# Third token projection block with the high and low halves of the weights side by side

## What was changed

The third block has 128 columns in the same slot that holds 256 for the others. Its high halves and low halves are put side by side for each k, `[high | low]`, in `w_high`. Per k, one matmul with the high tokens then has 256 moving columns (high by high to columns 0 to 127 of the bank, high by low to columns 128 to 255), and one with the low tokens has 128 columns and adds to columns 128 to 255. The evacuation adds the two halves of the bank. The mask, subtraction and copy of this block's weights go to strided places.

```diff
+        def w_sides(w):
+            return w[:, 0:2 * KD * P].rearrange("p (k c) -> p k c", k=KD)
...
                     dst = bank[5 + t % 2][:, 0:nw]
+                    if nw == P:
+                        sides, both = w_sides(w_high[n % 2]), bank[5 + t % 2]
+                        for k in range(KD):
+                            pe.matmul(both[:, 0:2 * P], h_high[:, k, tok], sides[:, k, :], start=k == 0, stop=False)
+                            ins = pe.matmul(both[:, P:2 * P], h_low[:, k, tok], sides[:, k, 0:P], start=False, stop=k == KD - 1)
+                        finish(ins, "token", b, tc)
+                        return
                     for k in range(KD):
                         at = slice(k * nw, (k + 1) * nw)
                         pe.matmul(dst, h_high[:, k, tok], w_high[n % 2][:, at], start=k == 0, stop=False)
...
+                def split_high_sides(n, par_):
+                    act.wait_ge(w_lowered, n + (l * SPLITS + 1))
+                    act.activation(w_sides(w_high[par_])[:, :, 0:P], w_sides(w_part[par_])[:, :, 0:P], ACT.Copy).then_inc(w_split, 1)
...
-                        split_high(BLOCKS_PROJ - 1, (BLOCKS_PROJ - 1) % 2, block_words(BLOCKS_PROJ - 1))
+                        split_high_sides(BLOCKS_PROJ - 1, (BLOCKS_PROJ - 1) % 2)
...
+                    if n == BLOCKS_PROJ - 1:
+                        lone = ring[n % RING][:, 0:KD * P].rearrange("p (k c) -> p k c", k=KD)
+                        part_ = w_sides(w_part[n % 2])[:, :, 0:P]
+                        dve.tensor_scalar(part_.bitcast(I32), lone.bitcast(I32), HIGH_BITS, None, ALU.bitwise_and).then_inc(w_masked, 1)
+                        dve.wait_ge(w_masked, l * SPLITS + (n + 1))
+                        dve.tensor_tensor(w_sides(w_high[n % 2])[:, :, P:2 * P], lone, part_, ALU.subtract).then_inc(w_lowered, 1)
+                        return
...
-                    dve.tensor_copy(vt[:, tc, b * 256:b * 256 + nw], bank[5 + (b * NQ + tc) % 2][:, 0:nw]).then_inc(token_out, 1)
+                    src = bank[5 + (b * NQ + tc) % 2]
+                    if nw == P:
+                        dve.tensor_reduce(vt[:, tc, b * 256:b * 256 + nw], src[:, 0:2 * P].rearrange("p (s c) -> p c s", s=2), AX_X, ALU.add)\
+                           .then_inc(token_out, 1)
+                    else:
+                        dve.tensor_copy(vt[:, tc, b * 256:b * 256 + nw], src[:, 0:nw]).then_inc(token_out, 1)
```

## The computation

```python
D_MODEL, SEQ, DEPTH = 1024, 512, 2
CH_HEADS, CH_HD = 4, 64
for l in range(DEPTH):
    proj = rms_norm(x, attn_norm[l]) @ w_in[l]
    h_mla, h_diff, h_ch = jnp.split(proj, [IN_MLA, IN_MLA + IN_DIFF], axis=-1)
    ...
# values of diff attention: 6 heads x 64 = 384 columns of h_diff
# values of chunk attention: 4 heads x 64 = 256 columns of h_ch
```

## The kernel as it stood

| | us |
|---|---|
| median of 3 runs | 2121.39 |
| lowest, highest | 2120.76, 2121.4 |
| span of the profiled execution, first to last instruction | 2119.3 |
| TensorE (PE) matmul, busy in that span | 1947.5 (92%) |
| VectorE (DVE) busy | 1280.3 (60%) |
| ScalarE (ACT) busy | 753.5 (36%) |
| GpSimd (POOL) busy | 784.6 (37%) |

### Profiler output for the unedited kernel

The page is one execution under the profiler, slowest core; times in us unless marked ns, Lnnn a source line. Parts: engine busy times, 40 slices in busy tenths (PEclk is TensorE's granted clock), DMA queues, the critical chain, the costliest instruction groups (busy, mean ns, idle before and its releaser), DMA issues.

```text
span 2119.3 us, 25838 instructions
## 1 busy us (share of the span) xinstructions
PE 1947.5 (92%) x8890; PEld 1358.8 (64%) x8891; DVE 1280.3 (60%) x2046; ACT 753.5 (36%) x1282; POOL 784.6 (37%) x1237
## 2 busy tenths in 40 slices
PE   7998899999999998988999999799999897987875
PEld 5873467888887884466888888567665476332332
DVE  7567667678745547467668854789937774111113
ACT  4256724334322346643334432312144631110010
POOL 0325766676401004766667610165612011111100
PEclk9999999999999999999999999999999997999998
DMA  4210122233224211122333232233222154899984
GB/s 161 90 63 24 58 90 101 108 109 119 92 96 143 95 58 41 56 81 83 109 119 109 91 105 102 104 109 126 101 79 80 70 209 188 353 423 422 424 372 180
DMA packets 44698, 293.71 MB, mean 139 GB/s; under 512 B 8188, under 2 KB 8444, under 8 KB 21424
## 3 DMA queue, kind: packets, MB, share of 16 engines
q1 hardware_dynamic: 32544, 253.30, 31.6%
q0 software_dynamic: 11040, 27.46, 3.5%
q10 hardware_dynamic: 1008, 11.53, 1.3%
HBM read 279.50 MB, written 25.17 MB: 144 GB/s over the span
## 4 chain that ended last, share of the span: by engine, by line
PE 77%; DVE 9%; DMA 7%; ACT 3%; issue 2%; POOL 0%; SPq 0%; ACTq 0%; DVEq 0%; POOLq 0%
PE bank L893 11%; PE bank L895 11%; PE bank L894 11%; DMA experts<-in_experts 6%; PE bank L1382 4%; PE bank L1106 3%; PE bank L1108 3%; PE bank L1107 3%; PE bank L1028 2%; PE bank L1042 2%; PE bank L1411 2%; PE bank L1137 2%; PE bank L1138 2%; PE bank L1139 2%; PE bank L1003 1%
## 5 line engine op out<-in xcount | busy, mean ns | idle before, releaser
L893 PE MATMUL bank<-h_high,w_high 128*128 128x512 f32 x1040 | 409.2, 393 | 17.1 <-ACT h_high L1749 12.5
L894 PE MATMUL bank<-h_low,w_high 128*128 128x512 f32 x1040 | 406.4, 391 | 0.0
L895 PE MATMUL bank<-h_high,w_low 128*128 128x512 f32 x1040 | 406.4, 391 | 0.0
L1637 ACT ACTIVATE w_high<-extra 128x2048 fp32r<-128x2048 f32 (+2 forms) x97 | 169.7, 1750 | 285.4 <-DVE w_low L2144 285.3
L2141 DVE TENSOR_SCALAR extra<-ring 128x2048 int32<-128x2048 int32 (+2 forms) x97 | 111.9, 1153 | 210.8 <-PE bank L895 114.9
L893 PEld LDWEIGHTS bank<-h_high,w_high 128*128 128x128 f32 x1040 | 196.4, 189 | 64.6 <-ACT w_high L1637 14.1
L894 PEld LDWEIGHTS bank<-h_low,w_high 128*128 128x128 f32 x1040 | 196.3, 189 | 41.1 <-issue 0.7
L895 PEld LDWEIGHTS bank<-h_high,w_low 128*128 128x128 f32 x1040 | 196.2, 189 | 41.3
L2144 DVE TENSOR_TENSOR w_low<-ring,extra 128x2048 fp32r<-128x2048 f32 (+2 forms) x97 | 204.7, 2111 | 3.3
L1382 PE MATMUL bank<-experts,rstd 128*64 128x512 f32 x496 | 142.7, 659 | 29.7 <-DMA experts<-in_experts 22.1
L1382 PEld LDWEIGHTS bank<-experts,rstd 128*64 128x64 f32 x496 | 46.3, 151 | 122.7 <-issue 121.6
(11 more groups left out here) (546 smaller groups left out, 4244.5 us busy)
## 6 DMA issues: line engine op xcount, KB each, us to landing
experts<-in_experts SPq DMA_DIRECT2D x29, 2048.0 KB, 31.1
ring<-in_w_ffn_in SPq DMA_DIRECT2D x44, 1024.0 KB, 4.8
experts<-in_experts SPq DMA_DIRECT2D x30, 1024.0 KB, 28.0
ring<-in_w_ffn_out SPq DMA_DIRECT2D x32, 704.0 KB, 4.0
ring<-in_w_feature SPq DMA_DIRECT2D x14, 1024.0 KB, 4.8
last_slot<-in_experts SPq DMA_DIRECT2D x5, 2048.0 KB, 30.7
ring<-in_w_rest SPq DMA_DIRECT2D x9, 1024.0 KB, 4.9
ring<-in_w_out SPq DMA_DIRECT2D x8, 1024.0 KB, 4.8
```

Source lines behind the costliest of these rows:

```text
L893: pe.matmul(dst, high[:, at], h_high[:, k, :], start=p == 0, stop=False)
L894: pe.matmul(dst, high[:, at], h_low[:, k, :], start=False, stop=False)
L895: return pe.matmul(dst, low[:, at], h_high[:, k, :], start=False, stop=p == KD - 1)
L1637: act.activation(w_high[par_][:, lo:words], w_part[par_][:, lo:words], ACT.Copy).then_inc(w_split, 1)
```

## Measured

About level: a run takes 0.36% less time than it did.

The changed kernel takes 2114.71 us (median of 5 runs, 2113.09 to 2115.94) beside 2121.4 us before (2120.76 to 2123.74): 6.69 us less, a ratio of 0.9964 with a 95% interval of 0.9952 to 0.9976. The interval stands for 5.1 to 10.2 us. The forecast was 2115.1 us, between 2113.3 and 2118.3.

The account below looks back on a forecast made before the run. TensorE was taken to bound the third block's token tiles: eight tiles saving 0.85 us each give 6.8 us, less some 0.5 us for uncovered waits, so 2121.4 - 6.3 = 2115.1 us, between 2113.3 and 2118.3.

Parts of the forecast that it names:

- the pace of the token tiles: Third block's token tiles in the attention: TensorE sets the pace, busy 13.50 of 13.50 us; VectorE's evacuations wait for it.
- 0.85 us a tile: Third block's token tiles: each costs 1.86 us instead of 2.71, so eight tiles save 6.8 us.
- The forecast price of the wide and narrow pair: Matmuls in the third block's tiles: 0.12 us for 256 columns plus 0.113 for 128, eight times a tile.
- ahead of no immediate matmul: VectorE's evacuation of each tile: its added 0.13 us falls on an idling engine, with no matmul immediately behind it.
- waits that the shorter tiles uncover: Attention around the third block's tiles: some 0.5 us in all taken off the saving.
- The strongest way to the other side: Tiles only fill time while scores and transposes await the softmax chain; nearly all saving returned, 2122.4 us; no separate chance.
- slightly longer at most: Third block's weight split: same number of words in strided pieces; a slightly longer split should stay hidden before the first tile.

## Looking back

### Why the prediction was right

**What bounds the stretch.** The forecast took TensorE as the pace of the token tiles, because it was busy 13.50 of 13.50 us while VectorE was busy 6.06. That held: after the change TensorE is busy 9.80 of 9.80 us there, and the stretch from the block's first matmul to the first matmul of the next projection fell from 15.31 to 12.12 us in the first layer and from 15.32 to 12.10 us in the second.

**The main cause.** The kernel is faster, by 6.69 us in the medians, because each token tile of the third block has 16 pairs of weight load and matmul in place of 24. The number of moving columns per k is the same, 384. TensorE goes at the pace of its loads of 128 columns: narrow matmuls start 0.113 us apart, and wide ones of 256 columns only a little more, 0.12 us. A tile went from 2.80 to 1.97 us, 0.83 us less, eight times: 6.6 us. With three narrow matmuls per k put back after the first k, and all else of the change kept, the kernel took 2122.5 us beside 2121.75 us before (ratio 0.9999, 0.9989 to 1.0008), and the stretch of the block kept only 0.28 us of its 3.19 us gain. That is what the one first k of each tile explains, an eighth of 3.3 us less the longer evacuation's 0.13 us, so nothing else in the change shortens the stretch. With the loads cut to 64 columns and twice as many matmuls, matmuls of the same 128 moving columns started 0.060 us apart: the price goes with the columns loaded, not with those that move. (That run also halves the rows that a matmul writes; the loads' even pace of 0.115 us in the changed kernel speaks for the load.) With the second matmul of each k widened to 256 columns too, a third more columns, the tile took only 0.11 us longer and the kernel 2116.15 us.

**The sum.** The forecast was 0.85 us a tile, 6.8 us in all, from 24 x 0.113 against 8 x (0.12 + 0.113); measured are 0.83 us a tile and 0.232 us per k. The forecast price of the wide and narrow pair was met although their starts are uneven (0.17 and 0.06 us): the even loads, 0.115 us apart, set the sum. It did not say that the load was the price, and did not need to, since it counted whole steps from the trace. That the total came within 0.4 us is partly luck: the interval of the measured gain runs from 5.1 to 10.2 us, and the profiled executions of these kernels, from 1312.93 to 1317.02 us for the part behind the block in the second layer, differ by some 4 us where no edit touches anything. The mechanism is borne out by the tiles in the trace.

**The evacuation.** It was forecast at 422 ns instead of 289, and measured at 422. It was also forecast to lie ahead of no immediate matmul. That step missed for the fourth tile of each layer: behind it VectorE mixes the maps that the next transposes take, and their start behind the scores went from 0.98 to 1.11 us, 0.13 us a layer. With the evacuation cut into four pieces, which makes it 0.20 us longer on every tile, the stretch grew by 0.19 us, the length of one and not of four; so three are hidden.

**What is given back.** The forecast took 0.5 us off the 6.8 for waits that the shorter tiles uncover, without naming one. The two stretches kept 3.19 and 3.22 us of 3.3 each, so some 0.2 us was given back, and the longer evacuation of the fourth tile accounts for it; no wait uncovered by shorter tiles was found. The strongest way to the other side, idle time that reappears between the tiles because the softmax chain is the real pace, did not happen: the work between the four tiles took 0.63, 0.16 and 0.94 us before and 0.63, 0.15 and 0.95 us after. From the block's first tile in one layer to that in the next the kernel is 659.87 - 656.57 = 3.30 us shorter, of which 3.19 us is the stretch's and 0.11 us no more than parts without the change vary by.

**The split.** Splitting the block's weights into strided places was forecast to take slightly longer at most and to stay hidden. It took no longer: 683 and 1226 ns on VectorE beside 683 and 1225, and 1043 ns on ScalarE beside 1047. It ended some 4.1 us before the first tile, which again starts with no gap behind the work before it (130.94 us, a transpose at 130.92).

### What to carry to other kernels

Read the distance between starts by form, as a mean over many steps. Where matmuls of 128 and 256 moving columns cost nearly the same, something that each pair of load and matmul pays once sets the pace, and work is saved by putting two narrow moving operands that share a stationary one side by side, not by streaming fewer columns. That it is the load shows only when the load is made smaller. Count load and matmul pairs, multiply by the step, and check that the engine has no idle time around them; here 6.4 of 6.6 us then stayed. For an effect this small, compare distances between the same two instructions within each trace; whole runs carry the variation of everything else. An added piece on an engine that idles is free only where nothing waits behind it: look at each place in the order, the last one above all.

### What the runs showed of the hardware

Starts of matmuls can be uneven while the loads are even: a narrow matmul behind a wide one was followed 0.06 us later by the next wide one, whose own load had begun only 0.05 to 0.06 us before. For fp32r the step was 0.060 us with loads of 64 columns and 128 moving ones, 0.112 us with 128 and 128, 0.115 us in the mean with 128 and moving ones of 256 and 128 by turns, and 0.120 us with 128 and 256. VectorE took 422 ns both to copy 128 x 256 words from a bank and to reduce 128 x 256 to 128 x 128, and 289 ns to copy 128 x 128: the reduce cost what a copy of the words it read costs, not of those it wrote. Masking and subtracting 128 x 1024 words took the same time with the results in one run or in strided pieces of 128 (683 and 683 ns, 1225 and 1226 ns). Four reduces of a quarter each, whose mean was 217 ns, ended 0.62 us after the first began.
